# RMSNorm in two stages, with the statistics of the next tile ahead of the normalise of this one

### What does this kernel compute?

```python
def rmsnorm(x, g):
    xf = x.astype(jnp.float32)
    y = xf * lax.rsqrt(jnp.mean(xf * xf, axis=-1, keepdims=True) + EPS)
    return (y * g.astype(jnp.float32)).astype(x.dtype)
...
    h = rmsnorm(x, norm1_g) * (1 + sc1) + sh1
    proj = jnp.einsum('btd,de->bte', h, w_in)
...
    x = x + g1 * mixed
    h = rmsnorm(x, norm2_g) * (1 + sc2) + sh2
    up = dwconv3(jnp.einsum('btd,df->btf', h, w_up), conv_w, conv_b)
```

### What was edited?

The helper that did one tile's whole norm is split in two. Stage a (square and sum, square root, reciprocal) is issued for tile t, and after it stage b (scale, transpose) with the multiply and the add for tile t-1. The scratch that the squares are written to has two buffers instead of one. Both norms of both parts use this.

```diff
-            junk = abf(153, [1024])
+            junk = [abf(153, [1024]), abf(171, [1024])]
...
-            def rms_and_transpose(src_ap, src_res, i, sidx):
-                xnb = xn[i % len(xn)]
-                xnres = 'xn%d' % (i % len(xn))
+            def rms_stage_a(src_ap, src_res, i, sidx):
+                jb = junk[i % 2]
                 sc = stat[:, sidx * 2:sidx * 2 + 1]
                 sr = stat[:, sidx * 2 + 1:sidx * 2 + 2]
                 sres = 'stat%d' % sidx
-                T.op('act', lambda: nc.scalar.activation(out=junk, in_=src_ap, func=AF.Square, accum_out=sc),
-                     reads=[src_res], writes=['junk', sres])
+                T.op('act', lambda: nc.scalar.activation(out=jb, in_=src_ap, func=AF.Square, accum_out=sc),
+                     reads=[src_res], writes=['junk%d' % (i % 2), sres])
                 T.op('act', lambda: nc.scalar.activation(out=sr, in_=sc, func=AF.Sqrt, scale=1.0 / D, bias=epsb[:, 0:1]),
                      reads=[sres, 'epsb'], writes=[sres + 'r'])
                 T.op('dve', lambda: nc.vector.reciprocal(out=sr, in_=sr), reads=[sres + 'r'], writes=[sres + 'r'])
+
+            def rms_stage_b(src_ap, src_res, i, sidx):
+                xnb = xn[i % len(xn)]
+                xnres = 'xn%d' % (i % len(xn))
+                sr = stat[:, sidx * 2 + 1:sidx * 2 + 2]
+                sres = 'stat%d' % sidx
                 T.op('act', lambda: nc.scalar.activation(out=xnb, in_=src_ap, func=AF.Copy, scale=sr),
                      reads=[src_res, sres + 'r'], writes=[xnres])
...
-            for t in range(NT):
-                xb = xt[t % 3]
-                xres = 'xt%d' % (t % 3)
-                T.dma('sp', xres, [lambda: nc.sync.dma_start(out=xb, in_=xin[part][t * 128:(t + 1) * 128, :])],
-                      writes=[xres])
-                pT, bres = rms_and_transpose(xb, xres, t, t % 8)
+            def a1_tail(t):
+                pT, bres = rms_stage_b(xt[t % 3], 'xt%d' % (t % 3), t, t % 8)
...
+            for t in range(NT + 1):
+                if t < NT:
+                    xb = xt[t % 3]
+                    xres = 'xt%d' % (t % 3)
+                    T.dma('sp', xres, [lambda: nc.sync.dma_start(out=xb, in_=xin[part][t * 128:(t + 1) * 128, :])],
+                          writes=[xres])
+                    rms_stage_a(xb, xres, t, t % 8)
+                if t >= 1:
+                    a1_tail(t - 1)
...
+            for s in range(NS + 1):
+                if s < NS:
+                    rms_stage_a(x1[:, s, :], 'x1_%d' % s, s, 8 + s % 8)
+                if s >= 1:
+                    n2_tail(s - 1)
```

More of the change, by code:

```diff
@@ L551, in build_nc @@
                      reads=[hres, 'modF'], writes=['hT%d' % t])
+            for t in range(NT + 1):
[7 more added lines that the diff above has]
+                    a1_tail(t - 1)
             T.barrier()
             T.dma('sp', 'mpool', [lambda: nc.sync.dma_start(out=mpool, in_=mpool_d)],
-                  reads=[], writes=['mpool'] + ['xt%d' % i for i in range(3)] + ['xn%d' % i for i in range(4)] + ['hmul%d' % i for i in range(4)] + ['junk'])
+                  reads=[], writes=['mpool'] + ['xt%d' % i for i in range(3)] + ['xn%d' % i for i in range(4)] + ['hmul%d' % i for i in range(4)] + ['junk0', 'junk1'])
             def inproj_tok(t, col0, dst_res):
@@ L871, in build_nc @@
             xn = [abf(169 + 2 * i, [1024]) for i in range(3)]
-            junk = abf(183, [1024])
+            junk = [abf(183, [1024]), abf(100.5, [1024])]
             dtmp_b = [af32(100.5, [512]), af32(184, [512])]
@@ L895, in build_nc, with n2_tail @@
                 T.op('dve', lambda: nc.vector.memset(h2T[:, :, 2049:2050], 0.0), writes=['h2halo1'])
-            for s in range(NS):
-                pT, bres = rms_and_transpose(x1[:, s, :], 'x1_%d' % s, s, 8 + s % 8)
+            def n2_tail(s):
+                pT, bres = rms_stage_b(x1[:, s, :], 'x1_%d' % s, s, 8 + s % 8)
                 hm = hmul[s % len(hmul)]
```

### Where does the old version spend its time?

How to read it: one execution, slowest core, us unless ns; L and a number is a source line. 1 busy time by engine, 2 the same in 40 slices (tenths; PEclk the granted TensorE clock), 3 DMA queues, 4 the chain that set the end, 5 groups by cost and what they waited for, 6 DMA issues and landing times.

```text
span 2686.2 us, 44372 instructions; the slowest of 8 cores (2654.8 to 2686.2 us)
## 1 busy us (share of the span) xinstructions
PE 2021.3 (75%) x11784; PEld 1140.5 (42%) x11784; DVE 1299.4 (48%) x3062; ACT 1210.7 (45%) x2781; POOL 779.0 (29%) x806
## 2 busy tenths in 40 slices
PE   3437888884439998999627788888846299999998
PEld 1214333331226665666313533333312166666665
DVE  0123255551236666666421345555612266666665
ACT  0141576770154444444353166767611454444443
POOL 3230000002744437343341000000027534464443
PEclk8657865566759999999858786566568599999999
DMA  9650000005650009200261000000054700084101
GB/s 138 120 155 1 17 17 16 17 1 157 56 74 1 2 1 107 56 33 33 78 175 46 1 16 17 1 17 17 1 164 36 94 2 1 2 78 70 41 34 40
DMA packets 129727, 129.67 MB, mean 48 GB/s; under 512 B 97730, under 2 KB 98116, under 8 KB 129232
## 3 DMA queue, kind: packets, MB, share of 16 engines
q0 software_dynamic: 110432, 60.04, 18.0%
q1 hardware_dynamic: 19056, 66.78, 7.2%
HBM read 170.06 MB, written 16.78 MB: 70 GB/s over the span
## 4 chain that ended last, share of the span: by engine, by line
PE 60%; issue 10%; DVE 9%; ACT 8%; DMA 7%; POOL 4%; DVEq 1%; ACTq 0%; POOLq 0%; SPq 0%
PE ps L946 20%; PE ps L989 11%; PE ps L778 7%; PE ps L722 7%; PE ps L562 5%; PE ps L848 4%; ACT s_arena L517 2%; DMA s_arena<-w_ada 2%; DMA s_arena<-w_out 2%; PE ps L524 2%; DVE s_arena L970 2%; ACT s_arena L640 1%; ACT s_arena L759 1%; DMA s_arena<-rpbG 1%; PE ps L585 1%
## 5 line engine op out<-in xcount | busy, mean ns | idle before, releaser
L946 PE MATMUL ps<-s_arena 128*128 128x258 bf16 x5632 | 679.2, 274 | 68.8 <-DVE s_arena L973 42.5
L946 PEld LDWEIGHTS ps<-s_arena 128*128 128x128 bf16 x5632 | 528.5, 97 | 220.9 <-issue 146.7
L973 DVE SCALAR_TENSOR_TENSOR s_arena<-ps,s_convw,s_arena 128x256 f32<-128x256 f32 x704 | 340.5, 484 | 74.7 <-DVE s_arena L970 1.8
L979 POOL TENSOR_TENSOR s_arena<-s_arena 128x256 bf16<-128x256 f32 x352 | 256.3, 729 | 402.3 <-DVE s_arena L973 360.9
L970 DVE SCALAR_TENSOR_TENSOR s_arena<-ps,s_convw,s_arena 128x256 f32<-128x256 f32 x704 | 334.4, 475 | 24.1 <-ACT s_arena L955 18.6
L778 PE MATMUL ps<-s_arena 128*128 128x256 bf16 (+3 forms) x808 | 269.8, 336 | 71.4 <-ACT s_arena L759 62.8
L989 PE MATMUL ps<-s_arena 128*128 128x512 bf16 x1408 | 312.3, 382 | 14.7 <-POOL s_arena L979 13.6
L759 ACT ACTIVATE s_arena<-ps 128x256 bf16<-128x256 f32 (+3 forms) x808 | 235.5, 328 | 153.5 <-DVE ps L739 78.7
L976 ACT ACTIVATE s_arena<-s_arena 128x256 f32<-128x256 f32 x352 | 145.3, 413 | 335.8 <-DVE s_arena L973 334.9
L955 ACT ACTIVATE s_arena<-ps,s_convb,s_convw 128x256 f32<-128x256 f32 x352 | 198.1, 563 | 216.3 <-PE ps L946 216.1
L524 PE MATMUL ps<-s_ident,s_arena 128*128 128x128 bf16 x568 | 71.8, 307 | 294.6 <-ACT s_arena L517 294.6
(11 more groups left out here) (73 smaller groups left out, 2052.0 us busy)
## 6 DMA issues: line engine op xcount, KB each, us to landing
s_arena<-w_up POOLq DMA_DIRECT2D x88, 256.0 KB, 13.9
s_arena<-xs SPq DMA_DIRECT2D x39, 512.0 KB, 10.0
s_arena<-xp SPq DMA_DIRECT2D x32, 512.0 KB, 11.4
s_arena<-w_ada POOLq DMA_DIRECT2D x48, 256.0 KB, 11.8
s_arena<-w_down POOLq DMA_DIRECT2D x44, 256.0 KB, 21.2
s_arena<-w_in POOLq DMA_DIRECT2D x16, 512.0 KB, 24.7
s_arena<-rpbG SPq DMA_DIRECT2D x8, 1024.0 KB, 4.9
yp<-s_arena SPq DMA_DIRECT2D x16, 512.0 KB, 2.7
```

Source lines behind the costliest of these rows:

```text
L946: ins = nc.tensor.matmul(pbk[:, 0:258], lhsT=wup_u[j][:, kc, which * 128:(which + 1) * 128], rhs=h2T[:, kc, g0:g0 + 258], start=(kc == 0), ...
L973: T.op('dve', lambda: nc.vector.scalar_tensor_tensor(out=buf, in0=pbk[:, 2:258], scalar=cw[:, ch, 2:3], in1=buf, op0=ALU.mult, op1=ALU.add ...
L979: T.op('pool', lambda: nc.gpsimd.tensor_tensor(out=G[:, gs_, :], in0=cv[st_], in1=sg[st_], op=ALU.mult), reads=['cv%d' % st_, 'sg%d' % st_ ...
```

### How long did it take before?

| | |
|---|---|
| time, median of 3 runs | 2705.27 us (2691.47 to 2789.04) |
| time of the profiled execution | 2688.09 us |
| its span on the slowest core | 2686.2 us |
| PE busy | 2021.3 us (75%) |
| DVE busy | 1299.4 us (48%) |
| ACT busy | 1210.7 us (45%) |
| POOL busy | 779.0 us (29%) |
| first norm, part 0 | about 112 to 193 us |
| second norm, part 0 | about 700 to 793 us |

### Faster or slower?

Run time went down by 2.1%.

The changed kernel takes 2635.84 us (median of 10 runs) against 2699.84 us of the kernel before (10 runs). Some runs here were disturbed on one half of the chip, which can lift a median of few runs, so the ratios leave such runs out. The ratio is 0.9785, with a 95% interval of 0.9762 to 0.9808: about 58 us faster.

The account below looks back on a forecast made before the run. ScalarE's work, about 2.6 us a tile, was taken to bound the second norm once its ring opened. From 2705 us it took 42 for the second norm and 5 for the first: 2658 us, range 2632 to 2688.

Parts of the forecast that it names:

- The ring in the second norm: Second RMSNorm: reciprocal moved ahead of the multiply cuts 4.10 us a tile to about 2.6, saving 42 us over two parts.
- ScalarE's own 2.57 us: Second RMSNorm: ScalarE's work in one turn, from start of normalise to end of square root, becomes the limit.
- Nearly all of it counts: End of second RMSNorm: DMA idles from about 770 us, the stage ends at 793, so weights hide little of the 42 us.
- The first norm, about 5 us: First RMSNorm, both parts: turn of (landing + 2.7)/2, 4.35 us against the old 4.10, counted as a 5 us gain.
- the landing: First RMSNorm: time for an input tile's load to arrive, taken as the median 6.0 us; early loads 11.7 us.
- the buffer loop: First RMSNorm: normalise queues behind the next tile's squares, so buffer freed to buffer used spans two turns instead of three.
- The strongest way to slower: First RMSNorm: all 38 loads landing in 11.7 us, turns of 7.2 us, 118 us more, near 2781 us; chance of slower 0.03.

### Why was the prediction right?

The main cause: before the change, VectorE took the reciprocal of the next tile only after the multiply of this one. That closed a ring through normalise, transpose, multiply and reciprocal of 4.10 us a tile. The change puts the reciprocal first, and a turn of the second norm takes 2.46 us. With VectorE's order changed alone that turn is 2.99 us, and the four norm stages lost 55.8 us (ratio 0.9809), against 57.2 us for the whole change (ratio 0.9785). With ScalarE's order changed alone the second norm stayed at 4.10 us a turn, and the kernel was 0.5% slower. With one scratch buffer for the squares in place of two the time was that of the change (0.9786).

**The ring in the second norm, about 42 us.** The forecast took 1.5 us off each of about 14 tiles in two parts. Right in mechanism and size: the traces give 22.0 and 23.8 us, 45.8 together. The forecast put all of it down to the reciprocal; VectorE's order alone brings 33.4 us of it, and the other 12.4 need ScalarE's squares one tile ahead as well. The turn was put at ScalarE's own 2.57 us, counted to the end of the square root; it is 2.46, because the next normalise starts before the square root has ended (743.62 against 743.71 us).

**Nearly all of it counts, since DMA falls idle before the stage ends.** Right, and only just. On the slowest core the first matmul behind the stage starts 2.69 us after the last add, as it did before, so the engines still end the stage; but the last down weight lands only 1.0 us before that matmul (767.85 against 768.87 us). A still faster norm would have brought about 1 us more on that core in part 0. At four of the 16 ends of this stage (8 cores, two parts) the weight already came last, by 0.9 to 2.4 us.

**The first norm, about 5 us.** The mechanism was right, the size was off: it gave 11.4 us. By the forecast a buffer, once freed, has two turns until it is used again, and these hold a load's landing and 2.7 us of ScalarE's work on a tile, so that a turn is (landing + 2.7)/2. The term that was mis-sized is the landing. The prediction put in the median of all sixteen loads, 6.0 us, and came to 4.35 us a turn. That median mixes the early loads, which share DMA with the weights, and the late ones; loads from 160 us on land in 3.4 us, which gives 3.05 us by the same formula, and the trace shows 3.11. The trace of before shows the same 3.4 us for the three loads issued between 165 and 185 us, so the figure was there to be read.

That the loop is what holds the first norm was then shown: with a fourth input buffer its late turns fall to 2.46 us, the two first norms take 64.5 and 77.5 us in place of 71.9 and 91.5, and the kernel reaches 0.9686 of the time before.

**A loss hidden in the gain.** The change is two moves, VectorE's (the reciprocal ahead of the multiply) and ScalarE's (the next tile's square and root ahead of this tile's normalise), and in the first norm they work against each other. VectorE's move alone brings the first norm to 67.9 and 84.5 us, 22.4 us less than before. ScalarE's move lets the square of tile t+1, which may still wait for its load, stand in front of the normalise that frees the buffer of tile t, and that takes 11 of the 22 us back (71.9 and 91.5 us). On its own it made these stages 15.9 us longer. In the second norm, whose tiles are already in SBUF, the same move brings 12.4 us more (65.5 and 67.1 against 71.8 and 73.2 us). The prediction named the buffer loop, but netted it as a small gain.

**The total and the chances.** 2658 us was forecast and 2635.84 measured, near the lower end of the range. Of the 22 us between them 10 are gain that the forecast missed (47 us against 57.2 in the four stages). The rest lies in its base: it subtracts from 2705.27 us, a median of 3 runs, while the profiled execution of the kernel before took 2688.09 us and that of the changed kernel 2628.36. Both errors pulled the same way, and the range was just wide enough for them. Faster by over 2% had the smaller chance, 0.40, against 0.57 for within 2%; the ratio of 0.9785 lies just beyond that line, and its interval reaches from 1.9% to 2.4%. The first norm's missing 6 us and the second norm's missing 4 us are what put it on the other side.

**The strongest way to slower.** The forecast named it as all 38 loads of the first norm landing in 11.7 us, which would give 2781 us. It did not come: in part 0 the loads next to the weights did land late (median 10.1 us for the eight issued before 150 us, about when the last weight lands), but the five issued from 160 us on took 3.4.

### What carries over to other kernels?

Where a tiled stage runs at a fixed turn although no engine is busy, list the order on each engine and look for a short operation that stands behind a long one it doesn't need; moving only that may bring nearly all that issuing a whole stage one tile ahead would (here 55.8 of 57.2 us). Working one tile ahead on the engine that also frees the input buffers lengthens, by a turn, the time that each buffer is held, so add a buffer, or leave that engine's order alone. When a load's landing time goes into a sum, take it from the stretch that the sum is about, not the median over stretches with and without other traffic.

### What did the runs show of the hardware that was not expected?

In the first norm of part 0 a load of 512 KB by the SyncE queue lands in 3.4 us (median of five) when nothing else moves, and in 10.1 us (median of eight) while the projection weights arrive. The Trainium skill gives in "DMA: Bandwidth & Descriptors", section "Anatomy of one DMA — SWDGE (gpsimd) path", about 2.0 us plus the bytes over 436 GB/s for a DMA that GpSimd issues. By that formula an estimate for 512 KB is 3.2 us; the shortest landing in the first norm of part 0 is 3.2 us too, so it comes close for these loads of another queue.

Changing ScalarE's order alone cost the first norm 7.4 and 8.5 us though its late turns stayed at 4.10 us. On the slowest core of each run ScalarE waited 16.1 us in all for tiles in the first norm of part 0 before, and 25.4 us with that order; its waits for the reciprocal fell from 17.2 to 15.2 us, and the stage of these two cores grew by 6.3 us, from 76.8 to 83.1. So the loss is waiting for loads, early on, next to the weights. That it comes from buffers freed one turn later is argued from the order of the instructions; no run shows it for this kernel alone.
